# Block 1's first norm applied at eviction, and compression matmuls dealt among dense ones

## What was changed

Activations of the first norm are split without the factor; the gain alone is applied. The factor is kept in `in_rb` and multiplied onto each result when VectorE evicts it. TensorE sums the squares. VectorE takes the turned input. The `hot` and block-1 constants are fetched on GpSimd's queue behind the input. Each of the four compression blocks (16 float32 products of 31 columns, which the profile shows as 32 matmul instructions) is dealt out, two products after each of the eight k-steps of the dense tiles a_b0, a_b1, s_q1 and s_k1. The last value tiles are computed with features on the partitions and turned during attention. The memory norm's sum is placed one dense tile later. The core of the diff:

```diff
+        def square_sum(eng, k):
+
+            eng.wait_ge(big_sq, k + 1)
+            nc.tensor.matmul(bank[BIG_BANK][:, :], ones, tile(sq, k % 2), start=k == 0, stop=k == 7).then_inc(big_add, 1)
+
+        def in_factor(eng):
+
+            eng.wait_ge(big_add, 8)
+            link(eng, "act", nc.scalar.activation(in_rb[:, :], bank[BIG_BANK][:, :], ACT.Ln, bias=eps_col, scale=1.0 / D))
+            nc.scalar.activation(in_rb[:, :], in_rb[:, :], ACT.Exp, scale=-0.5).then_inc(big_rb, 1)
...
@@ gpsimd
             eng.dma_start(const_sb[:, 0:SHARED], A["consts"][:, 0:SHARED]).then_inc(const_in, 16)
+            nc.gpsimd.memset(small[:, 60:62], 0.0)
+            eng.wait_ge(x_in[1], 16)
             eng.dma_start(hot_sb, A["hot"]).then_inc(hot_in, 16)
+            split_weights(eng, "ckv")
             eng.dma_start(const_sb[:, SHARED:SHARED + b1_cols],
                           A["consts"][:, SHARED:SHARED + b1_cols]).then_inc(const1_in, 16)
-            nc.gpsimd.memset(small[:, 60:62], 0.0)
-            big_sum(eng, "in1")
-            split_weights(eng, "ckv")
...
@@ tensor
-            def compress(kv, half):
+            def features_and_compress(name, kv, half):
...
-                for m in range(2):
-                    for j in range(8 * half, 8 * half + 8):
-                        last = nc.tensor.matmul(b[:, 32 * m:32 * m + N_CMP],
...
+                for k in range(KT):
+                    features(name, ks=(k,))
+                    if k == 0:
+                        slot_ready(eng, f"cmp{kv}{half}")
+                    m = k // 4
+                    for jw in (2 * (k % 4), 2 * (k % 4) + 1):
+                        j = 8 * half + jw
+                        last = nc.tensor.matmul(b[:, 32 * m:32 * m + N_CMP], w[:, jw * 256 + m * P:jw * 256 + (m + 1) * P],
+                                                blk[:, j, :], start=m == 0 and j == 0, stop=m == 1 and j == 15)
                 last.then_inc(tile_filled if half else cmp_read, 1)
...
             features("cq0", big="in1")
+            square_sum(eng, 6)
+            square_sum(eng, 7)
...
             features("a_u0")
-            b = open_tile(eng, "memss")
-            eng.wait_ge(mem_sum, 1)
-            nc.tensor.matmul(b[:, 0:256], ones, acc[:, 0:256], start=True, stop=True).then_inc(tile_filled, 1)
             turn_query(2)
             norm_sums(eng, "mk1")
             features("a_u1")
             turn_query(3)
-            compress(0, 0)
+            b = open_tile(eng, "memss")
+            eng.wait_ge(mem_sum, 1)
+            nc.tensor.matmul(b[:, 0:256], ones, acc[:, 0:256], start=True, stop=True).then_inc(tile_filled, 1)
             norm_sums(eng, "mk2")
-            features("a_b0")
-            compress(0, 1)
+            features_and_compress("a_b0", 0, 0)
             norm_sums(eng, "mk3")
-            features("a_b1")
+            features_and_compress("a_b1", 0, 1)
...
-            tokens_wide("s_v0", "s_v0", (0, 1))
-            tokens_wide("s_v1", "s_v0", (2, 3))
+            features("s_v1")
...
+                if u in STICK_TURN_AT:
+                    i = STICK_TURN_AT.index(u)
+                    turn_tokens(eng, f"svt{i}", f"s_v{i}", sv_raw[i])
...
@@ scalar
-            for k in range(KT):
-                take(f"x{k}", xt(k))
+            for k in range(4):
                 taken(eng, f"x{k}")
                 big_square(eng, "in1", k)
-            round_weights(eng, "cq1")
-            eng.wait_ge(bias_rep, 1)
-            big_factor(eng, "in1")
-            big_round(eng, "in1")
-            take("cq0", ar(CQ))
+            eng.wait_ge(cols_out, 1)
+            for k in range(4):
+                gained_high(eng, "in1", k)
+            for k in range(4, 8):
+                taken(eng, f"x{k}")
+                big_square(eng, "in1", k)
+                gained_high(eng, "in1", k)
+                if k > 5:
+                    round_weights(eng, f"cq{k - 6}")
+            in_factor(eng)
...
@@ vector
-            big_apply(eng, "in1")
...
+            def take_normed(name, dst, rows=P):
                 b = filled(eng, name)
-                nc.vector.tensor_copy(dst, b[0:rows, 0:w]).then_inc(taken_dve, 1)
+                nc.vector.tensor_tensor(dst, b[0:rows, :], in_rb[0:rows, :], ALU.mult).then_inc(taken_dve, 1)
```

More of the change, by code:

```diff
@@ L189, in two_blocks @@
             pass
+        in_rb = sb("in_rb", S)
         prob = sb("prob", 2 * S)
@@ L417, in two_blocks @@
         for k in range(KT):
-            plan(f"x{k}", "act")
+            plan(f"x{k}", "dve")
         def plan_bias(h, kind):
@@ L421, in plan_bias @@
                 plan(f"{kind}{h}{i}", "dve")
-        plan("cq0", "act")
+        plan("cq0", "dve")
         plan_bias(0, "strip")
-        plan("cq1", "act")
+        plan("cq1", "dve")
         plan_bias(0, "fwd")
-        plan("ckv", "act")
+        plan("ckv", "dve")
         plan_bias(1, "strip")
@@ L431, in two_blocks @@
         plan_bias(1, "fwd")
-        plan("kcvc", "act")
+        plan("kcvc", "dve")
         plan_bias(2, "strip")
         plan("nvt", "dve")
-        plan("kskw", "act")
+        plan("kskw", "dve")
         plan_bias(2, "fwd")
@@ L438, in two_blocks @@
         plan("mq1", "act")
-        plan("n_q0", "act")
+        plan("n_q0", "dve")
         plan_bias(3, "strip")
@@ L442, in two_blocks @@
         plan("mq3", "act")
-        plan("n_q1", "act")
+        plan("n_q1", "dve")
         plan_bias(3, "fwd")
@@ L446, in two_blocks @@
             plan(f"mk{h}", "act")
-        plan("a_c0", "act")
+        plan("a_c0", "dve")
         plan("mv0", "dve")
         plan("mv1", "dve", "small", True)
-        plan("a_c1", "act")
+        plan("a_c1", "dve")
         for k in range(8):
@@ L453, in two_blocks @@
         plan("a_u0", "dve")
+        plan("a_u1", "dve")
         plan("memss", "act")
-        plan("a_u1", "dve")
         plan("a_b0", "dve")
+        plan("a_b1", "dve")
         plan("hid0", "dve", in_bank=6)
-        plan("a_b1", "dve")
-        plan("s_q0", "act")
+        plan("s_q0", "dve")
+        plan("s_q1", "dve")
         plan("kc", "act")
-        plan("s_q1", "act")
-        plan("s_k0", "act")
+        plan("s_k0", "dve")
+        plan("s_k1", "dve")
         plan("hid1", "dve", in_bank=6)
-        plan("s_k1", "act")
+        plan("s_v0", "dve")
         plan("vc", "dve")
-        plan("s_v0", "dve", in_bank=2)
         plan("s_v1", "dve", in_bank=3)
+        plan("svt0", "dve", in_bank=2)
+        plan("svt1", "dve", in_bank=4)
         for kv in range(2):
@@ L506, in two_blocks @@
             for i in range(2):
-                split(f"{t}{i}", t, P * i, last="s_v1" if t == "s_v" else None)
+                split(f"{t}{i}", t, P * i)
         for m in range(8):
@@ L820, in big_sum @@
                 if k == 0:
-                    if b:
-                        eng.wait_ge(big_ss, b)
+                    if b > 1:
+                        eng.wait_ge(big_ss, b - 1)
                     nc.gpsimd.tensor_copy(acc[:, 0:w], s_k).then_inc(big_add, 1)
@@ L837, in big_factor @@
             w = bigs[b][3]
-            eng.wait_ge(big_ss, b + 1)
+            eng.wait_ge(big_ss, b)
             link(eng, "act", nc.scalar.activation(rb[:, 0:w], bank[BIG_BANK][:, 0:w], ACT.Ln, bias=eps_col,
@@ L868, in big_apply, with gained_high @@
             rest(7)
-        def gained_high(eng, name, k, last_tile):
+        def gained_high(eng, name, k, last_tile=None):
             src, _, gain, _ = bigs[big_at[name]]
-            nt_free(eng, last_tile, k)
+            if last_tile:
+                nt_free(eng, last_tile, k)
             nc.scalar.activation(nt(k)[0], src(k), ACT.Copy, scale=col(gain, k)).then_inc(big_high, 1)
@@ L895, in big_round @@
             for k in range(8):
-                eng.wait_ge(big_tmp, 8 * ("in1", "mix").index(name) + k + 1)
+                eng.wait_ge(big_tmp, k + 1)
                 nc.scalar.activation(nt(k)[0], big_before(k), ACT.Copy).then_inc(big_high, 1)
@@ L1616, in two_blocks @@
         mem_back = sem("mem_back")
+        STICK_TURN_AT = (2, 4)
         MEM_KEY_AT = [6 + 29 * i // 16 for i in range(32)]
@@ L1633, in two_blocks @@
         rope_scratch = ar(SV, 2)
+        sv_raw = ar(AV), ar(KCD)
         row_stage = ar(24)[:, 0:2 * P].rearrange("r (g p) -> r g p", p=P)
@@ L1732, in _ @@
             split_weights(eng, "a_u1")
-            eng.wait_ge(big_ss, 1)
             for k in range(8):
@@ L1774, in _, with turn_input @@
             eng.wait_ge(const_in, 16)
-            for k in range(KT):
[L1776 to L1782, removed]
+            def turn_input(k):
+                eng.wait_ge(x_in[k // 4], 16)
                 b = open_tile(eng, f"x{k}")
@@ L1786, in _ @@
                 last.then_inc(tile_filled, 1)
-            big_total(eng, "in1")
+            for k in range(4):
+                turn_input(k)
+            square_sum(eng, 0)
+            square_sum(eng, 1)
+            eng.wait_ge(cols_in, 16 * len(column_loads))
```

(140 more changed lines are left out.)

## The program it belongs to

```python
def rms_norm(x, w):
    x32 = x.astype(f32)
    y = x32 * lax.rsqrt(jnp.mean(x32 * x32, axis=-1, keepdims=True) + EPS)
    return (y * w.astype(f32)).astype(x.dtype)

def compress_tokens(kv, cmp_idx, pos, w1, w2):
    B = kv.shape[0]
    blocks = kv[:, cmp_idx] + pos
    hdn = jax.nn.silu(blocks.reshape(B, blocks.shape[1], -1) @ w1)
    return hdn @ w2

def first_block(x, ...):
    ...
        h = rms_norm(x, norm1_w[l])
        cols = split_cols(h @ w_in[l], IN_SIZES)
    ...
```

## The kernel as it stood

| what | value |
|---|---|
| median of three runs | 1916.95 us |
| the profiled execution, its own time | 1922.77 us |
| its span in the profile | 1920.9 us |
| TensorE matmuls busy | 1822.8 us (95%) |
| VectorE busy | 938.4 us (49%) |
| ScalarE busy | 698.9 us (36%) |
| GpSimd busy | 209.9 us (11%) |
| mean granted TensorE clock | 0.962 |

### One profiled run, no edit

How to read it: one execution, slowest core, us unless ns; L and a number is a source line. 1 busy time by engine, 2 the same in 40 slices (tenths; PEclk the granted TensorE clock), 3 DMA queues, 4 the chain that set the end, 5 groups by cost and what they waited for, 6 DMA issues and landing times.

```text
span 1920.9 us, 21029 instructions
## 1 busy us (share of the span) xinstructions
PE 1822.8 (95%) x8142; PEld 1387.9 (72%) x8142; DVE 938.4 (49%) x1682; ACT 698.9 (36%) x1264; POOL 209.9 (11%) x171
## 2 busy tenths in 40 slices
PE   4989999998999999998899989998999999999997
PEld 3657756655788888886666668885687888888885
DVE  3343245533545333334444478884445466556333
ACT  4343223454433232233344445553234332223222
POOL 3342100000200000002000033330110200000001
PEclk7998879989999999999999999999999999999998
DMA  6242201013233232232211101111421223232221
GB/s 165 84 125 88 88 1 45 23 66 110 66 120 108 88 101 97 88 109 77 88 45 45 55 23 55 55 56 45 153 88 45 66 95 103 88 103 94 90 86 44
DMA packets 122196, 152.24 MB, mean 79 GB/s; under 512 B 8779, under 2 KB 110561, under 8 KB 121458
## 3 DMA queue, kind: packets, MB, share of 16 engines
q1 hardware_dynamic: 118288, 137.85, 22.6%
q0 software_dynamic: 2112, 10.71, 1.6%
q10 hardware_dynamic: 1698, 2.35, 0.4%
HBM read 144.90 MB, written 6.00 MB: 79 GB/s over the span
## 4 chain that ended last, share of the span: by engine, by line
PE 89%; DVE 3%; ACT 2%; issue 2%; POOL 2%; ACTq 1%; POOLq 0%; DVEq 0%
PE bank L1804 47%; PE bank L1856 14%; PE bank L1182 3%; PE bank L1570 3%; PE bank L1133 2%; PE bank L2057 2%; PE bank L2060 2%; PE bank L1044 2%; PE bank L2162 2%; PE bank L2133 1%; POOL acc L826 1%; PE bank L750 1%; PE bank L1052 1%; PE bank L1946 1%; PE bank L1831 1%
## 5 line engine op out<-in xcount | busy, mean ns | idle before, releaser
L1804 PE MATMUL bank<-act_high,w_high 128*128 128x512 f32 x1344 | 548.9, 408 | 14.2 <-DVE act_low L861 9.4
L1804 PE MATMUL bank<-act_high,w_low 128*128 128x512 f32 x1344 | 528.2, 393 | 0.0
L1804 PE MATMUL bank<-act_low,w_high 128*128 128x512 f32 x1344 | 528.0, 393 | 0.0
L633 ACT ACTIVATE w_high<-ring 128x1024 fp32r<-128x1024 f32 x222 | 234.1, 1056 | 603.6 <-PE bank L1804 407.0
L657 DVE TENSOR_TENSOR w_low<-ring,w_high 128x1024 fp32r<-128x1024 f32 x202 | 254.0, 1259 | 238.5 <-ACT w_high L633 238.5
L1804 PEld LDWEIGHTS bank<-act_high,w_high 128*128 128x128 f32 x1344 | 255.5, 190 | 86.4 <-issue 26.6
L1804 PEld LDWEIGHTS bank<-act_low,w_high 128*128 128x128 f32 x1344 | 256.1, 191 | 53.6 <-issue 5.0
L1804 PEld LDWEIGHTS bank<-act_high,w_low 128*128 128x128 f32 x1344 | 254.9, 190 | 55.1
L1856 PE MATMUL bank<-act_high,w_high 128*128 128x512 f32 x416 | 162.0, 389 | 2.3 <-DVE arena L2924 1.2
L1856 PE MATMUL bank<-act_high,w_low 128*128 128x512 f32 x416 | 161.9, 389 | 0.0
L1856 PE MATMUL bank<-act_low,w_high 128*128 128x512 f32 x416 | 161.8, 389 | 0.0
(11 more groups left out here) (326 smaller groups left out, 2283.4 us busy)
## 6 DMA issues: line engine op xcount, KB each, us to landing
ring<-in_ffn_w SPq DMA_DIRECT2D x32, 1024.0 KB, 5.4
ring<-in_w_in SPq DMA_DIRECT2D x28, 1024.0 KB, 5.3
ring<-in_w_up SPq DMA_DIRECT2D x22, 1024.0 KB, 5.1
ring<-in_w_down SPq DMA_DIRECT2D x11, 1024.0 KB, 4.9
ring<-in_w_mem_kv SPq DMA_DIRECT2D x8, 1024.0 KB, 5.3
ring<-in_cmp_w SPq DMA_DIRECT2D x4, 1024.0 KB, 7.8
ring<-in_w_out SPq DMA_DIRECT2D x4, 1024.0 KB, 5.3
ring<-in_w_mix_out SPq DMA_DIRECT2D x4, 1024.0 KB, 5.2
```

The source lines that it names most:

```text
L633: nc.scalar.activation(part(w_high, name), raw_part(name), ACT.Copy).then_inc(w_rounded, 1)
L1804: last = nc.tensor.matmul(b[0:rows, :], w[:, k, 0:rows], a, start=k == 0 and n == 0, stop=k == KT - 1 and n == 2)
```

## Forecast, written ahead of the run

In the first 235 us TensorE is busy nearly all the time, so its few waits and the half-clock stretches behind them count. Sum: 5 + 5 + 7 + 4 - 2 = 19 us, so 1898 us; range 1885 to 1910.

## Measured

The edit hardly moved the run time (-0.42%).

The changed kernel took 1908.65 us (median of 19 runs, 1899.72 to 1916.28); the kernel before took 1916.81 us in 19 runs beside it (1911.05 to 1924.19). The ratio is 0.9958, with a 95% interval of 0.9942 to 0.9974.

A forecast was written before the change was run, and what follows sets the result against it.

The forecast's parts named there:

- start: First dense tile: first matmul at 30.7 us, tile and two sums of squares done at 38.5 us; gain 5 us.
- memory norm's wait and low clock: At the memory norm: its 3.2 us wait and about 2 us of half clock behind it go; gain 5 us.
- compression dealt out: Four compression blocks: the clock holds, 10 us, less about 0.1 us for each of 32 switches; 7 us net.
- stall ahead of the last value tiles: Before the last value tiles: the 3.6 us wait for a split and 2.4 us of half clock go.
- waits for VectorE and weights: About 18 more VectorE evictions, mostly hidden, and the query weights' load one dense step later: 1 to 2 us lost.
- attention, transposes included: Block 1's attention: eight extra transposes of the last value tiles take back 2 us.
- Last value tiles: Wait for a split and half clock behind it go, eight extra transposes take back 2 us; gain 4 us.

The follow-up runs named there:

- a dense tile more: The changed kernel with the last value tile computed twice, 24 more dense matmuls just ahead of attention: 1917.87 us.

## Afterwards

### Why the forecast of 19 us met 8.2 us

Two terms of the forecast failed, of about the same size. The larger loss is the clock in the opening of block 1's attention. The change turned the last two value tiles by eight transposes that it put there, among attention's first, small units, and the forecast priced them at 2 us. Attention took 7.2 us more in the first traces, because the stretch at half clock (a granted clock of 0.5, 1.2 GHz) in its opening lasted 41 us instead of 27 us. The other is the start, where ready operands were to gain 5 us and gained 0.3 us.

The terms of the forecast, against the first trace of either kernel:

| term | forecast, us | in the two traces, us |
|---|---|---|
| start | 5 | 0.3 |
| memory norm's wait and low clock | 5 | 5.0 |
| compression dealt out | 7 | 9.4 |
| stall ahead of the last value tiles | 6 | 6.0 |
| waits for VectorE and weights | -2 | -2.1 |
| attention, transposes included | -2 | -7.2 |
| all that follows | 0 | -2.3 |
| sum | 19 | 9 |

The medians of the timed runs give 8.2 us. What lengthened the part behind attention by 2.3 us was not looked into.

- **Start.** Wrong. With the norm's factor applied at eviction the first dense tile was to run and end earlier. The first bias table began at 43.68 us instead of 43.95 us. The forecast let the first dense matmul run at 30.7 us, and gave its tile and two sums of squares 7.8 us; the matmul ran at 33.43 us, and tile and sums took 10.3 us. The matmul came late because ScalarE did: it waited 2.8 us for TensorE's sums (there are two buffers for the squares, and the first two sums took 3.8 us, where two took 1.9 us once the clock was full) and 1.6 us for VectorE's copy of the turned input, so its rounding of the first weights ended at 30.9 us. GpSimd's split behind it took 2.4 us where 2.2 us were assumed. The tile then ran at half clock from 33.4 to 39.5 us. Before, VectorE's products came 1.27 us apart and the three matmuls of each took 1.28 us at half clock, so making the products ready earlier could not speed up that part. The last two sums take 1.8 us more behind the tile.
- **Memory norm.** Right. Its sum was placed one dense tile later, and the 3.2 us wait for it and the half clock behind it went: the dense tile before it began 0.2 us later than in the kernel before, the one behind it 4.8 us earlier. A wait of 2.0 us for VectorE's rotation of the last query then took part of it back, which the forecast had allowed for VectorE.
- **Compression dealt out.** Its small matmuls were dealt among dense ones. The clock was priced right, the switches were not. The stretch takes 54.7 us instead of 64.1 us, and its granted clock is 1.00 instead of 0.84, which alone is worth about 10 us (0.16 of 64.1 us). The 32 switches between dense and narrow matmuls, priced at 0.1 us each, then cost, by what is left of these 10 us, about 1 us in all instead of 3 us. The weights' later release caused no wait.
- **Last value tiles.** The stall ahead of them was priced well: 6.0 us in the two traces, and put back alone it cost 7 us (1911.0 to 1918.1 us). The transposes were mis-sized. Together the new value tiles bring no gain where 4 us were forecast: with the token-wise tiles and their stall put back (and the norm's factor left out of them) the kernel took 1906.6 us, against 1911.0 us on the same chip with the change as it is (intervals overlap).

By the timed runs, all of the change but the value tiles is worth 10.2 us (1916.8 to 1906.6 us), where 5 + 5 + 7 - 2 = 15 us were forecast, short by the start's 5 us; and the value tiles take some 2 to 4 us back where they were to bring 4 us.

That transposes in the opening can do this is shown by one pair of kernels. Eight such transposes with their two evictions, added alone to the kernel with token-wise value tiles, raised the time from 1906.6 to 1915.3 us, by 8.7 us, although TensorE spends only 2.2 us on them: attention rose from 146.3 to 155.2 us in the traces and the stretch at half clock from about 14 to 31 us, with the same waits.

Over all eleven traces attention's time follows that stretch, by about 0.5 us for each us at half clock:

| transposes | us at half clock in the opening, and attention's us |
|---|---|
| none: before (twice), token-wise value tiles | 27: 152.5; 27: 152.6; 14: 146.3 |
| in the opening: as changed (twice), a dense tile more, the stall back, added to token-wise tiles | 41: 159.7; 31: 155.2; 41: 159.7; 38: 158.2; 31: 155.2 |
| at attention's end: alone, the stall back, value tiles in halves | 14: 147.0; 38: 157.7; 31: 154.7 |

In these traces the stretch with transposes in the opening was never under 31 us, without any never over 27 us; with them at the end it took either length.

Two rivals fell. That the stall ahead of attention had kept the clock up in it: with the stall back alone attention took 158.2 us and the kernel 1918.1 us. That the 256-column matmuls of the token-wise form did: value tiles computed in 256-column halves took 1909.8 us, against 1907.2 us in one piece.

In the pair of kernels with and without added transposes, attention began at 224.6 and 224.7 us and the clock went to half about 4 us later, among small matmuls; it rose again at 260.6 us with them and at 244.7 us without. The Trainium skill, "TensorE: Matmul & The Clock Gate", Part 4, says that transposes do not count as busy for the clock in the way that other matmuls do. The traces agree with the direction (the clock stayed low for longer with them) but cannot tell whether the transposes failed to count or only postponed the larger units.

What stays open is how much of the loss in the changed kernel is the transposes'. Moving them to attention's end recovered only 3.8 and 3.9 us in two pairs of kernels (1911.0 to 1907.2 us, 1918.1 to 1914.2 us, intervals overlapping), less than the 8.7 us that adding them cost. And a kernel with the stall and with its transposes at the end took 1914.2 us, 7.5 us more than the token-wise one, which has the same stall and no transposes: its opening stayed at half clock for 38 us against 14 us. So something else that came with the new value tiles costs about as much. Which of this is chance and which belongs to the way in which TensorE arrives at attention was not separated.

### What to carry to other kernels

A short operation put into a stretch where TensorE's matmuls are small may cost more than its own duration (8.7 us for 2.2 us of transposes here): if the clock is at half there, ask what it does to the moment at which the clock rises again. When stalls are removed ahead of such a stretch, compare the moment at which it begins and the moment at which it ends: the first can be as forecast while the second is not. And where operands arrive no slower than the low clock lets TensorE use them, making them ready earlier gains little: the first dense tile took 9.2 us before and 8.4 us with all operands ready.

### What the runs showed of the hardware

The length of the half-clock stretch in the same opening differed between executions of one kernel: 41 and 31 us in two traces of the changed kernel, with attention at 159.7 and 155.2 us. Its timed runs spread over 16.6 us. The Trainium skill, "TensorE: Matmul & The Clock Gate", Part 1, calls the number of slow matmuls variable from run to run, as it depends on the phase in which the kernel begins. The two traces agree in that the length varies, here in a stretch 220 us into the kernel; no run here shows the phase as its reason. The same part puts the cost of the clock's ramp under 1% of a typical kernel's span. What eight transposes added to attention here, 8.9 us of 1906 us, is 0.5%, and still more than the whole measured gain.

A kernel's traced run need not be its typical one: both traced runs of the kernel before took 1922.8 us, where its medians were 1916.2 to 1916.8 us.
